# The opening of a six-layer block kernel: eight modulation pieces in buffers of their own, and a normalisation that goes by pairs of blocks

**Profile.** One profiled execution on the slowest core, in us unless ns is written; L12 is line 12 of the kernel. 1 busy time (PEld: TensorE's weight loads), 2 busy tenths in 40 slices (PEclk: granted clock), 3 DMA queues, 4 the chain that ended last, 5 costly groups with the idle time before them and its releaser, 6 DMA issues.

```text
span 2570.5 us, 43741 instructions
## 1 busy us (share of the span) xinstructions
PE 2388.9 (93%) x18398; PEld 2276.2 (89%) x18398; DVE 1758.8 (68%) x2884; ACT 1218.5 (47%) x1914; POOL 380.7 (15%) x370
## 2 busy tenths in 40 slices
PE   2999979999999799997999899999998999998998
PEld 1998979998989799987999778999997999877997
DVE  4775868877757777768777677766777754555444
ACT  3454445555544365544543455434545444445443
POOL 1020140011200310101400203102002201103101
PEclk9999989999999899988999999999999999898999
DMA  7664757775657667753577413775732755222552
GB/s 285 222 222 149 283 199 262 262 258 205 216 174 270 238 225 299 262 205 115 205 287 281 162 66 130 281 279 197 258 136 99 271 205 181 99 99 83 197 181 83
DMA packets 74110, 522.32 MB, mean 203 GB/s; under 512 B 8214, under 2 KB 8250, under 8 KB 12730
## 3 DMA queue, kind: packets, MB, share of 16 engines
q1 hardware_dynamic: 73914, 519.53, 56.2%
HBM read 518.45 MB, written 1.05 MB: 202 GB/s over the span
## 4 chain that ended last, share of the span: by engine, by line
PE 83%; DVE 7%; POOL 3%; ACT 3%; issue 2%; DMA 2%; SPq 0%; POOLq 0%; DVEq 0%; ACTq 0%
PE banks_b L456 16%; PE banks_b L457 16%; PE banks_b L458 16%; PE banks_a L600 5%; PE banks_a L602 5%; PE banks_a L601 5%; PE banks_b L491 2%; PE banks_b L492 2%; PE banks_b L493 2%; PE banks_b L474 2%; PE banks_b L475 2%; DVE w L1776 1%; PE banks_b L480 1%; DMA raw<-in_w_mg 1%; DVE raw L1793 1%
## 5 line engine op out<-in xcount | busy, mean ns | idle before, releaser
L1776 DVE TENSOR_TENSOR w<-raw,w 128x1024 fp32r<-128x1024 f32 (+1 forms) x716 | 840.7, 1216 | 412.5 <-ACT w L1199 412.1
L456 PE MATMUL banks_b<-h,w 128*128 128x256 f32 x3208 | 925.8, 289 | 28.0 <-POOL h L2542 16.5
L457 PE MATMUL banks_b<-h,w 128*128 128x256 f32 x3208 | 915.0, 285 | 0.0
L458 PE MATMUL banks_b<-h,w 128*128 128x256 f32 x3208 | 914.8, 285 | 0.0
L1199 ACT ACTIVATE w<-raw 128x1024 fp32r<-128x1024 f32 (+1 forms) x716 | 693.4, 1018 | 349.2 <-PE banks_a L602 104.5
L456 PEld LDWEIGHTS banks_b<-h,w 128*128 128x128 f32 x3208 | 623.0, 194 | 35.2 <-issue 21.7
L457 PEld LDWEIGHTS banks_b<-h,w 128*128 128x128 f32 x3208 | 623.6, 194 | 3.0 <-issue 2.9
L458 PEld LDWEIGHTS banks_b<-h,w 128*128 128x128 f32 x3208 | 623.2, 194 | 0.0
L1793 DVE CUSTOM_DVE_ANT_0 raw<-raw,c_rows 128x1024 f32<-128x1024 f32 x288 | 382.4, 1364 | 36.3 <-DMA raw<-in_w_ada 18.9
L600 PE MATMUL banks_a<-y,w 128*128 128x256 f32 x1056 | 299.8, 284 | 0.0
L602 PE MATMUL banks_a<-y,w 128*128 128x256 f32 x1056 | 298.9, 283 | 0.0
(11 more groups left out here) (364 smaller groups left out, 3411.3 us busy)
## 6 DMA issues: line engine op xcount, KB each, us to landing
raw<-in_ada_w SPq DMA_DIRECT2D x96, 1024.0 KB, 5.0
raw<-in_ffn_in SPq DMA_DIRECT2D x88, 1024.0 KB, 5.0
raw<-in_w_ada SPq DMA_DIRECT2D x48, 1024.0 KB, 4.9
raw<-in_w_up SPq DMA_DIRECT2D x44, 1024.0 KB, 5.0
raw<-in_ffn_out SPq DMA_DIRECT2D x44, 1024.0 KB, 4.9
raw<-in_w_in SPq DMA_DIRECT2D x40, 1024.0 KB, 4.9
raw<-in_w_mg SPq DMA_DIRECT2D x24, 1024.0 KB, 4.9
raw<-in_w_down SPq DMA_DIRECT2D x22, 1024.0 KB, 4.9
```

Of the source, the lines that this page charges most:

```text
L456: pe.e.matmul(out, w[:, k, 0, c], act[:, k0 + k, 0, :], start=(k == 0), stop=False)
L457: pe.e.matmul(out, w[:, k, 0, c], act[:, k0 + k, 1, :], start=False, stop=False)
L458: m = pe.e.matmul(out, w[:, k, 1, c], act[:, k0 + k, 0, :], start=False, stop=(k == kts - 1))
L1776: dve.e.tensor_tensor(lo, raw, hi.bitcast(F32), ALU.subtract).then_inc(*up("dve_w_lo", t, z))
```

**Old kernel.**

| what | value |
|---|---|
| time, median of 3 runs | 2572.76 us (2572.36 to 2577.29) |
| the profiled execution: time, span | 2572.3 us, 2570.5 us |
| TensorE matmul busy | 2388.9 us, 93% of the span |
| VectorE, ScalarE, GpSimd busy | 68%, 47%, 15% |
| mean granted TensorE clock | 0.966 |
| chain that ended last | TensorE 83%, VectorE 7%, GpSimd 3%, ScalarE 3%, DMA 2% |
| VectorE's first modulation reduction | starts at 14.48 us |
| one modulation reduction in the opening | 1.22 us |
| condition row, columns, input: size of the loads | 512 KB, 369 KB, 1,024 KB |
| TensorE's waits from 50 to 320 us | 25.7 us ahead of its first weight product, then 2.9 us (2 waits at L843) and 0.9 us |

**Task.**

```python
def rms_norm(x, g):
    xf = x.astype(F32)
    y = xf * lax.rsqrt(jnp.mean(xf * xf, axis=-1, keepdims=True) + EPS)
    return (y * g).astype(x.dtype)

def modulate(h, shift, scale):
    return h * (1.0 + scale[:, None, :]) + shift[:, None, :]

def hybrid_layer(x, c_act, norm1_g, norm2_g, w_ada, b_ada, w_in, ...):
    mod = c_act @ w_ada + b_ada
    shift1, scale1, gate1, shift2, scale2, gate2 = jnp.split(mod, 6, axis=-1)
    h = modulate(rms_norm(x, norm1_g), shift1, scale1)
    (rq, rk, rv, rg, gq, ...) = jnp.split(h @ w_in, split_points, axis=-1)
    ...
```

**Patch.** The first eight modulation pieces of layer 0 leave the ring and go to five buffers of their own, cut from the arena. Their order is now 0, 4, 1, 5, 2, 6, 3, 7: a quarter of the shift, then the same quarter of the scale. VectorE works on two blocks as soon as their shift and scale columns are there; the root of the mean square is computed after the fourth modulation piece, and ScalarE computes it before it rounds the first two weight pieces, not after. SyncE first sends the condition row, the columns, two modulation pieces, the input and only the 128 columns of constants that the squares' mean needs; the other always-used constants come behind the eighth modulation piece, and of the selection tables `pick` and `unpick` (1,536 columns) only 4 partitions instead of 128. The constants of the phase (`const1`) are sent after weight piece 4 of the plan; before, they were sent after entry 8 of a plan that held the modulation pieces too. TensorE waits for the other always-used constants ahead of the first product, where it also waits for `const1`.

```diff
     always = {
+        "mean_d": np.full((P, P), 1 / D, f),
         "ident": np.eye(P, dtype=f),
-        "mean_d": np.full((P, P), 1 / D, f),
...
+EARLY, EARLY_SLOTS = [0, 4, 1, 5, 2, 6, 3, 7], 5
+TODO = [(0, n) for n in EARLY] + [(0, n) for n in range(len(EARLY), N_ADA1)] + ...
...
+        early = [arena[:, i * PIECE:(i + 1) * PIECE] for i in range(EARLY_SLOTS)]
... (TensorE)
                 piece("rq", 0, 0, ("act_out", "rq", l, 0))
                 pe.wait_ge(*landed("in_const1"))
+                pe.wait_ge(*landed("in_const0"))
+                pe.wait_ge(*landed("in_pick"))
                 piece("rq", 1, 1, ("act_out", "rq", l, 1))
...
-            pe.wait_ge(*landed("in_const0"))
+            pe.wait_ge(*landed("in_mean"))
             begin = Norm(0, proj, 1)
... (ScalarE)
             begin = Norm(0, lambda: landed("in_x"), 0, 0)
             for k in range(KT // 2):
                 begin.before(k)
+            begin.root()
             round_piece()
             round_piece()
-            begin.end()
+            begin.tiles()
... (VectorE)
+                if n < len(EARLY):
+                    raw = early[n % EARLY_SLOTS]
+                    dve.wait_ge(*landed(f"early{n}"))
+                else:
+                    planned(("ada", n))
+                    raw = raw_ring[raw_of(("ada", n)) % RAW]
+                    dve.wait_ge(*raw_landed(("ada", n)))
...
+                def first_tiles(self, k):
+
+                    s, r = self.s, slice(2 * k, 2 * k + 2)
+                    mod_ready(0, k + 4)
+                    dve.e.scalar_tensor_tensor(out=gain_sb[:, r], in0=mod[:, 8 + 2 * k:10 + 2 * k], scalar=1.0, in1=col(self.gain, 2 * k, 2),
+                                               op0=ALU.add, op1=ALU.mult).then_inc(*up("dve_step", s, "gain", k))
+                    after(("dve_step", s, "newton", 2))
+                    self.scaled(2 * k)
+                    self.scaled(2 * k + 1)
...
-            dve.wait_ge(*landed("in_const0"))
             dve.wait_ge(*landed("in_cols"))
             begin = Norm(0, None, "norm1_g0", 0, 0)
-            ada_until(0, 3)
-            begin.end(apart=True)
-            rest_of_piece()
-            rest_of_piece()
-            ada_until(0, 8)
-            begin.columns()
-            begin.tiles()
+            for k in range(KT // 2):
+                ada_step()
+                ada_step()
+                if k == 0:
+                    continue
+                if k == 1:
+                    begin.end(apart=True)
+                    begin.first_tiles(0)
+                    rest_of_piece()
+                    rest_of_piece()
+                begin.first_tiles(k)
+            book.close("dve", ("norm", 0))
... (SyncE)
+            def first(n):
+
+                if n >= EARLY_SLOTS:
+                    sp.wait_ge(*at("dve_ada", n - EARLY_SLOTS, 1))
+                sp.e.dma_start(early[n % EARLY_SLOTS], a["w_ada"][(0, EARLY[n])]).then_inc(*landed(f"early{n}"))
+
...
             load(c_rows, "c_rows")
             load(cols, "cols")
+            first(0)
+            first(1)
             load(flat(x), "x")
-            load(c0, "const0")
+            sp.e.dma_start(c0[:, 0:P], a["const0"][:, 0:P]).then_inc(*landed("in_mean"))
             late = plan.index(("w", no[("up", 1, 5)])) if plan else None
             for n in range(len(plan)):
+                if n < 2:
+                    first(2 * n + 2)
+                    first(2 * n + 3)
                 weights(n)
-                if n == 8:
+                if n == 1:
+                    first(6)
+                    first(7)
+                    n0 = where0["pick"][0]
+                    sp.e.dma_start(c0[:, P:n0], a["const0"][:, P:n0]).then_inc(*landed("in_const0"))
+                    sp.e.dma_start(c0[0:4, n0:], a["const0"][0:4, n0:]).then_inc(*landed("in_pick"))
+                if n == 4:
                     load(c1[:, 0:a["const1"].shape[1]], "const1")
-                    sp.wait_ge(*landed("in_const0"))
                     load(rows[:, 0:256], "lam")
...
```

More of the change, by code:

```diff
@@ L65, in constants @@
     }
[L66 to L70, removed]
     def swap(group, half):
@@ L87, in constants @@
     always["inv16"] = inv
+    pick = np.zeros((P, HEADS, S), f)
+    for h in range(HEADS):
+        pick[h, h] = 1
+    always["pick"] = pick.reshape(P, -1)
+    always["unpick"] = -pick[:, :, :P].reshape(P, -1)
     first = {"swap128": swap(128, 64)}
@@ L201 @@
 MOD = [0, 48, 96, 144, 192, 240]
-TODO = [(l, n) for l in range(2) for n in range(N_ADA1)] + [(2 + i, n) for i in range(4) for n in range(2 * N_ADA2)]
+EARLY, EARLY_SLOTS = [0, 4, 1, 5, 2, 6, 3, 7], 5
+TODO = [(0, n) for n in EARLY] + [(0, n) for n in range(len(EARLY), N_ADA1)] + [(1, n) for n in range(N_ADA1)] + [(2 + i, n) for i in range(4) for n in range(2 * N_ADA2)]
 ADA_NO = {x: n for n, x in enumerate(TODO)}
@@ L1242, in end, with root @@
                 def end(self):
+                    self.root()
+                    self.tiles()
+                def root(self):
                     s = self.s
@@ L1255, in end, with tiles @@
                     act.e.activation(root, root, ACT.Exp, scale=-0.5).then_inc(*up("act_step", s, "root"))
+                def tiles(self):
+                    s = self.s
                     for t in range(KT):
@@ L1784, in ada_step @@
                 state["ada"] += 1
-                planned(("ada", n))
                 g, k = TODO[n]
-                raw = raw_ring[raw_of(("ada", n)) % RAW]
                 out = mod[:, MOD[g] + 2 * k:MOD[g] + 2 * k + 2]
-                dve.wait_ge(*raw_landed(("ada", n)))
+                if n < len(EARLY):
[5 more added lines that the diff above has]
+                    dve.wait_ge(*raw_landed(("ada", n)))
                 after(("act_step", "c_rows" if g < 2 else "c_rows2"))
```

**Estimate beforehand.** It took TensorE to bind the kernel from its first weight product on, so that product's 11.4 us earlier start carries to the end: 2572.8 - 11.4 = 2561.4 us, range 2557 to 2566 us.

**Effect.** Run time stayed within half a per cent, down by 0.44%.

The changed kernel takes 2562.13 us (median of 5 runs, 2559.53 to 2564.42). Its ratio to the kernel before is 0.9956, 95% interval 0.9945 to 0.9967: 11.3 us, or 0.44%, less. That ratio is to four executions of the kernel before timed beside it (2572.36 to 2577.29 us, median 2573.5); a fifth took 3353.38 us and is left out. The prediction said 2561.4 us.

The account below looks back on a forecast made before the run.

Parts of the forecast that it names:

- the lead travels to the end: After the first product: TensorE binds, further waits up to 320 us total 2.9 us, so its gain should reach the end.
- the credit to the buffers: Opening loads: the change removes buffer waits for modulation pieces; the last came 9.53 us after its buffer's release at 42.69 us.
- The wait that ends last: Ahead of TensorE's first product: the wait for the phase constants (1,088 KB), queued behind all eight modulation pieces, ends last.
- The size of that wait: Phase constants land at 44.6 us; TensorE begins at about 44.7 us instead of 56.09, 11.4 us less.
- the byte sum: Loads up to the phase constants: 17.0 MB, 4.57 MB fetched by 14.48 us, the other 12.4 MB at 412 GB/s take 30.1 us.
- The length of the first product: TensorE's first weight product keeps its length, slow clock at its start included.
- the prediction's sum: Whole kernel: 2572.8 us less the 11.4 us earlier first product gives 2561.4 us.
- The blocks and the pairs: Normalised input: blocks 0 to 5 no longer wait for piece 7; six ready before the last two at about 44 to 46 us.
- Fewer constants in front: Opening queue: selection tables shrink from 128 partitions to 4, leaving about 790 KB of other constants.
- The rival: Opening's queue at 319 GB/s throughout: 17.0 MB end at 56.6 us, kernel 2573.3 us, no gain; within 0.2% given 0.06.

**Why the prediction came out right, and which of its steps missed.**

**The main cause of the gain.** What TensorE's first weight product waits for last comes 10 us sooner, and all of the later work keeps its distance from it. In the kernel before, the last wait was for a modulation piece that landed at 52.22 us, in a queue that had moved nothing from 28 to 36 us. In the changed kernel the loads stream without a gap (411 to 423 GB/s from 10 to 40 us), and the last wait is for the phase constants, landed at 46.04 us. So the product starts at 46.09 us instead of 56.09, and the kernel takes 2562.13 us instead of 2573.5 us (ratio 0.9956, interval 0.9945 to 0.9967). That the lead travels to the end is seen over six kernels, the two of the change and four variants: the span less the start of the first instruction behind that product is 2499.9 to 2502.3 us in all of them, while that start moves from 54.22 to 69.35 us.

**What keeps the queue full: the prediction gave the credit to the buffers, and no run separates them from the rest.** Three parts of the change bear on it. Buffers of their own take the modulation loads out of waits for the ring, in which SyncE stood 31.5 us for modulation pieces and 15.3 us for weights in the first 60 us before. The root of the mean square, made ahead of the rounding, lets VectorE go on at 21.03 us; before, it stood idle 8.42 us for the mean, until 30.44 us, and until the low part was made behind that, two of the three ring buffers held weights. The longest wait of the loads, 13.3 us, was for one of these. And the first modulation pieces, sent ahead of the input, let VectorE begin at 7.95 us instead of 14.48. The prediction gave the last two no term. As a rough estimate, taking from the trace before only VectorE's wait of 4.41 us for the last modulation piece, all else unmoved, puts the first product at 51.7 us, under half of the 10 us. So the gain belongs to the opening's new order as a whole; how much is the buffers' stays open.

**The wait that ends last: right.** The prediction said that the product would stop waiting for modulation pieces and begin to wait for the phase constants. The trace names that load, landed at 46.04 us. A run shows that it binds: with TensorE's waits for constants moved behind the first product, the product started at 30.82 us and the kernel took 2556.51 us, 5.6 us less than the changed kernel. Calling a load the releaser from the list alone isn't proof: with the selection tables loaded in full, the list named ScalarE, whose block came at the same moment by chance.

**The size of that wait: the step that missed.** The prediction let the constants land at 44.6 us, and the first product start at 44.7. They landed at 46.04. The reason is one term of the byte sum: it put the narrow weight piece of 512 KB into the place ahead of the constants, and what stood there was another modulation piece of 1,024 KB, issued at 31.43 us, since VectorE's plan takes one more such piece as it starts on the weights of the layer. (Entry 4 of the plan, which the account of the change calls a weight piece, is that modulation piece; the narrow piece went out only at 51.38 us.) With 512 KB more the same sum gives (17.51 - 4.57) MB / 412 GB/s + 14.48 us = 45.9 us, 0.1 us off. The run with the constants issued ahead of that modulation piece started the product at 43.60 us, 2.5 us sooner. So the method was sound and one item was read wrong from the plan. That it then comes within 0.1 us is in part chance: the queue was full only to 44 us, and the last of the bytes came slowly.

```profile
44.00:45.00 1.00, 0.00 (x0) 0.00 (x0) 1.00 (x1) 0.00 (x0) 0.00 (x0) 0.50 0.32 131
45.00:46.00 1.00, 0.00 (x0) 0.00 (x0) 0.93 (x6) 0.13 (x1) 0.00 (x0) 0.50 0.09 32
```

This tail of some 2 us is not in the sum. It is made up for by a rate a little above 412 GB/s, and by a start from 4.57 MB of whole loads at 14.48 us, when the trace before had moved about 5.1 MB (319 GB/s over 10 us, then 412 to 422), parts of later loads among them.

**The length of the first product: a second, smaller miss.** The prediction held it constant. From its start to the next instruction it took 13.26 us before and 14.19 us in the changed kernel's profile. Its matmuls of 256 columns start 0.21 us apart at first and 0.12 us apart later; the slow spacing lasted from 56.09 to about 59.6 us before, and from 46.09 to about 51.6 us after:

```profile
51.37 0.40 PE L476 MATMUL banks_b<-h,w 128*128 128x256 f32 x1
51.59 0.31 PE L477 MATMUL banks_b<-h,w 128*128 128x256 f32 x1
51.73 0.28 PE L476 MATMUL banks_b<-h,w 128*128 128x256 f32 x1
```

The stretch at the lower of the clock's two levels, 1.2 GHz, was 2.0 us longer: 25 matmuls against 16, each some 0.09 us slower, which is 0.8 of the 0.93 us (an estimate from these rows). No run ties it to a part of the change: the same product took 13.56 us with all eight blocks made after the last modulation piece, 13.56 us with the phase constants one load sooner, and 13.81 us with the selection tables in full.

**How near the number came.** With both misses 9.1 us of the predicted 11.4 us are there behind the first product in the profiled run; put into the prediction's sum, that gives 2572.8 - 9.1 = 2563.7 us. The profiled run took 2564.39 us, one of the two slowest of five; the median shows 11.3 us less than before, while the five spread over nearly 5 us. That the predicted time is only 0.7 us off is luck within that spread.

**The blocks and the pairs: nearly right, and worth nothing that can be seen here.** The prediction had six blocks ready before the product began and the last pair at 44 to 46 us. ScalarE began the last two at 45.87 and 46.87 us, the second 0.9 us late, and six were there by 40.7 us. But with all blocks made after the last modulation piece, in the same buffers, the kernel took 2563.44 us (ratio 0.9962, 0.9949 to 0.9976), no difference from the changed kernel that can be resolved: TensorE needs about 1.7 us for a block (13.56 us for eight), so a late row of blocks, one a microsecond, keeps ahead of it. Whether working on two blocks at a time pays where nothing else holds the product back is not shown: no run undoes the pairs with the waits for constants out of the way.

**Fewer constants in front: right, and small.** Loading the selection tables on 128 partitions instead of 4 put 0.76 MB ahead of the phase constants and moved the product's start by 1.5 us, against 1.8 us by the bytes.

**The rival.** The prediction named one way to no gain: the queue at 319 GB/s throughout the opening. That rate is of a stretch that includes the first two microseconds, in which hardly anything moved (8 GB/s in the changed kernel). Once running, the queue moved 411 to 423 GB/s in each stretch of 10 us up to 40 us. The Trainium skill, "DMA: Bandwidth & Descriptors", section "Bandwidth", has about 358 GB/s for each core when both cores that share a memory stream, and 425 GB/s measured for 16 MB, issued from GpSimd, with the neighbour core idle. This kernel runs on one core, and its trace agrees with the second figure.

**What to carry to other kernels.**

When a change removes the wait that an engine stands in, list everything else that the same instruction waits for, and date each by the bytes in the queue ahead of it over the queue's rate; take those bytes from the real order of the loads, item by item, since one wrong item of 512 KB is 1.3 us. A load that the first product doesn't read should not be waited for ahead of it: here the wait for phase constants, used only by the next instruction, hid 5.6 us more. And an overlap that looks like the heart of a change (blocks by pairs) can be idle while the plain parts (buffers, and an order of steps, that let loads stream) make the gain. Where a change has several such parts, undo each alone before giving one of them the credit.

**What the runs showed of the hardware that was not expected.**

The slow start of TensorE's products was not of fixed length here, and it came again after short pauses. With the waits for constants moved behind the first product, that product ran in three parts, and each part began with matmuls 0.21 us apart: from 30.82 to about 36.1 us, after a pause of 2.87 us again from 40.14 to about 42.9 us (granted clock 0.50 from 40 to 43 us), and after one of 3.32 us again from 46.91 to about 49.7 us (0.57 from 46 to 50 us). In the last part, on which the product's end hangs, 13 of 16 matmuls were slow; at 0.09 us each that is some 1.2 us (an estimate) that the earlier start did not bring. The Trainium skill, "TensorE: Matmul & The Clock Gate", Part 1, has it that the throttled state is the default, that activity releases it, and that how many matmuls run slowly differs from run to run of one kernel. The traces agree in that every first product here starts slowly (16 slow matmuls before the change, 25 after); two profiled executions of one kernel are not here to compare.

The granted clock that the profile prints must be held against the spacing of the matmuls: in the kernel before it shows 1.00 from 50 to 60 us, though the products there start at 0.21 us spacing, while the changed kernel shows 0.50 from 30 to 50 us with that same spacing at its start.
